# Encoder layer on eight cores: down weights made resident for the last quarter, its down projection done tile by tile, one earlier down pass moved behind the attention

## The edit

- In the list, the pass dn(2, 2), of the third quarter, is put behind the mark `end`: seven of its pieces ahead of the attention transpose aT(3, 3), four behind it, with uT(3, 2) after them.
- The output projection of the last tile starts with the four conv products of both halves and takes the four attention products last.
- The last quarter's down weights don't use the ring. While up(3) runs, the SyncE queue loads all 22 chunks (256 KB each) into the place of the keys, values and queries, and behind them four tiles of the residual; the outputs have a buffer for each tile.
- The last quarter's down projection goes tile by tile: pieces 0 to 6 of tiles 0 and 1, then pieces 7 to 10 of both, then tiles 2 and 3 whole. Tile 0 uses the two PSUM banks of the attention output; the others rotate over six.
- The last tile's normalised rows are made by VectorE, not GpSimd.

```diff
     def wo(w, t):
...
+        if (w, t) == (3, 3):
+
+            for hf in range(2):
+                half(1, "wo", w, t, hf, (4, 5), True, False)
+                half(1, "wo", w, t, hf, (6, 7), False, False)
+            for hf in range(2):
+                half(1, "wo", w, t, hf, (0, 1), False, False)
+                half(1, "wo", w, t, hf, (2, 3), False, True)
+                put(len(weight) - 1, "ln1h", w, t, hf)
...
+    def dn_last(t, lo, hi):
+
+        for hf in range(2):
+            for i in range(lo, hi):
+                half(1, "dl", t, hf, i)
+            if hi == 11:
+                put(len(weight) - 1, "dnh", 3, t, hf)
+        if hi == 11:
+            for kind in ("rs3", "ln2o", "st"):
+                put(len(weight) + 1, kind, 3, t)
...
-            dn(k, j)
-            idle(1)
-            uT(k + 1, j)
-            if j == 2:
+            if (k, j) == (2, 2):
 
                 end = len(weight)
-                aT(k + 1, 3)
+                dn(2, 2, 0, 7)
+                aT(3, 3)
+                dn(2, 2, 7, 11)
+                uT(3, 2)
+            else:
+                dn(k, j)
+                idle(1)
+                uT(k + 1, j)
+                if j == 2:
+                    aT(k + 1, 3)
...
-    for p in range(4):
-        dn(3, p)
+    dn_last(0, 0, 7)
+    dn_last(1, 0, 7)
+    dn_last(0, 7, 11)
+    dn_last(1, 7, 11)
+    dn_last(2, 0, 11)
+    dn_last(3, 0, 11)
...
+        elif key[:3] == ("dn", 3, 0):
+            b = 4 + key[3]
         else:
 
-            b = (6, 7, 0, 1, 2, 3)[(u - tail0) % 6]
+            b = (6, 7, 0, 1, 2, 3)[turn % 6]
+            turn += 1
...
+        AR.top = kt_top
+        AR.limit = qt_end
+        wdt = AR.alloc([NFC, 1024], BF16)
...
-            RING += [("up", w_, u) for u in range(44)] + [("dn", w_, u) for u in range(44)]
+            RING += [("up", w_, u) for u in range(44)] + [("dn", w_, u) for u in range(44) if w_ < 3]
...
                     if q == 3:
                         load_next(("up", w, n))
+                        if w == 3 and n == 1:
+
+                            e.wait_ge(S("pe_pv"), NQB * NKT)
+                        if w == 3 and 2 <= n < 2 + NFC:
+                            e.dma_start(out=wdt[:, n - 2, :], in_=wdn_s[n - 2]).then_inc(S("wdt_in"), 16)
+                        if w == 3 and n == 2 + NFC:
+
+                            e.wait_ge(S("x1_out0"), 16 * 9)
+                            e.wait_ge(S("x1_out1"), 16 * 8)
+                            for t in range(4):
+                                e.dma_start(out=xdl[:, t, :], in_=x1_s[1537 + 128 * t:1665 + 128 * t, :]).then_inc(S("xdl_in"), 16)
...
+            def dn_last(t, hf, i):
+                u = USE[("dn", 3, t, hf)]
+                if (t, hf) == (0, 0):
+                    if i == 0:
+                        e.wait_ge(S("wdt_in"), 16 * NFC)
+                    e.wait_ge(S("gt_rdy"), NFC * 3 + 2 * i + 2)
+                if i == 0:
+                    take(u)
+                for cc in (2 * i, 2 * i + 1):
+                    mm = e.matmul(ps[:, bank(u), :], lhsT=GT[:, cc, t * 128:(t + 1) * 128], rhs=wdt[:, cc, hf * 512:(hf + 1) * 512],
+                                  start=(cc == 0), stop=(cc == NFC - 1))
+                if i == 10:
+                    mm.then_inc(S("pe_f"), 1)
...
+                if i == 16:
+
+                    e.wait_ge(S("u2n_rdy"), 16)
+                    e.wait_ge(S("ln_r2"), 17)
+                    e.wait_ge(S("pe_f"), USE[("uT", 3, 1)] + 1)
+                    e.tensor_scalar(out=u2n[0], in0=x1b[0], scalar1=fmv2[0][:, 0:1], scalar2=frs2[0], op0=ALU.subtract, op1=ALU.mult).then_inc(S("u2n_rdy"), 1)
```

More of the change, by code:

```diff
@@ L205, in wo @@
     def wo(w, t):
[L206 to L209, removed]
+        if (w, t) == (3, 3):
[8 more added lines that the diff above has]
+            for hf in range(2):
+                for part in range(4):
+                    half(1, "wo", w, t, hf, (2 * part, 2 * part + 1), part == 0, part == 3)
+                put(len(weight) - 1, "ln1h", w, t, hf)
         h = len(weight)
@@ L234, in up, with dn @@
                 runs.add(len(weight))
-    def dn(w, p):
+    def dn(w, p, lo=0, hi=11):
         tp, hf = divmod(p, 2)
-        put(len(weight), "xd", w, p)
-        for i in range(11):
+        if lo == 0:
+            put(len(weight), "xd", w, p)
+        for i in range(lo, hi):
             for k in range(2):
                 half(1, "dn", w, p, i, k)
+        if hi < 11:
+            return
         h = len(weight)
@@ L348, in number_uses @@
                 put(kind, w, t)
-        for w, t, hf, part in later("wo", h):
-            if part == 3:
+        for w, t, hf, ks, first, final in later("wo", h):
+            if final:
                 put("wo", w, t, hf)
@@ L359, in number_uses @@
                 put("dn", w, 2 * (p // 2) + k, p % 2)
+        for t, hf, i in later("dl", h):
+            if i == 10:
+                put("dn", 3, t, hf)
     return use
@@ L366, in banks @@
 def banks():
-    bank, count, prev, last, seen = [], [], [], {}, {}
+    bank, count, prev, last, seen, turn = [], [], [], {}, {}, 0
     tail0 = USE[("aT", 3, 3)]
@@ L439, in build_program @@
         ident = AR.alloc([128], BF16)
+        kt_top = AR.top
         kT = AR.alloc([SEQ], BF16)
@@ L442, in build_program @@
         qT = AR.alloc([NQB, 512], BF16)
+        qt_end = AR.top
         qTe = AR.alloc([4, 2], BF16)
@@ L493, in build_program @@
         ao = [AR.alloc([4, 512], BF16) for _ in range(2)]
+        wo_top = AR.top
         wo = AR.alloc([8, 1024], BF16)
@@ L562, in build_program @@
         frs2 = [AR.alloc([1], F32) for _ in range(2)]
+        AR.top = kt_top
+        AR.limit = qt_end
+        wdt = AR.alloc([NFC, 1024], BF16)
+        AR.top = mark_win
+        AR.limit = wo_top
+        xdl = AR.alloc([4, 1024], F32)
+        AR.top = wo_top
+        AR.limit = wo_top + 16384
+        ydl = AR.alloc([4, 1024], F32)
         def mcol(c):
@@ L944, in store @@
                 e.wait_ge(S("y2_rdy"), o + 1)
-                e.dma_start(out=out_d[128 * o:128 * o + 128, :], in_=yd[t % 2]).then_inc(S(f"out{t % 2}"), 16)
+                e.dma_start(out=out_d[128 * o:128 * o + 128, :], in_=ydl[:, t, :] if w == 3 else yd[t % 2]).then_inc(S(f"out{t % 2}"), 16)
             def gated_last(b, cc):
@@ L1136, in take @@
                     e.wait_ge(S("exp_rdy"), NITEM)
+                elif BANK[u] < 6:
+                    e.wait_ge(S("at_on"), 2 * NQB)
                 return bank(u)
@@ L1285, in wo_aT, with wo_mm @@
                 mm.then_inc(S("pe_f"), 1)
-            def wo_mm(w, t, hf, part):
+            def wo_mm(w, t, hf, ks, first, final):
                 u = USE[("wo", w, t, hf)]
                 n = 2 if w == 4 else 128
[L1290 to L1293, removed]
+                if ks[0] == 0 and w < 4:
+                    evacuated(USE[("aT", w, t)])
+                if first:
+                    if w == 4 and hf == 0:
                         e.wait_ge(S("fold"), 8)
@@ L1300, in wo_mm @@
                 c0 = 0 if w == 4 else 2 + 512 * w + 128 * t
-                for k in range(2 * part, 2 * part + 2):
+                for k in ks:
                     if k < 4:
@@ L1305, in wo_mm @@
                         lt = cT[:, k - 4, c0:c0 + n]
-                    mm = e.matmul(ps[:n, bank(u), :], lhsT=lt, rhs=wo[:, k, hf * 512:(hf + 1) * 512], start=(k == 0), stop=(k == 7))
-                if part == 3:
+                    mm = e.matmul(ps[:n, bank(u), :], lhsT=lt, rhs=wo[:, k, hf * 512:(hf + 1) * 512], start=(first and k == ks[0]), stop=(final and k == ks[1]))
+                if final:
                     mm.then_inc(S("pe_f"), 1)
@@ L1373, in filler @@
                     wo_aT(w, t)
-                for w, t, hf, part in later("wo", h):
-                    wo_mm(w, t, hf, part)
+                for w, t, hf, ks, first, final in later("wo", h):
+                    wo_mm(w, t, hf, ks, first, final)
                 for w, t in later("uT", h):
@@ L1383, in filler @@
                     dn(w, p, i, k)
+                for t, hf, i in later("dl", h):
+                    dn_last(t, hf, i)
             done = 0
@@ L1920, in dn_half @@
                 filled(u)
[L1921 to L1925, removed]
+                y, xin = (ydl[:, t, :], xdl[:, t, hs]) if w == 3 else (yd[t % 2], xd[t % 2])
+                if w == 3:
+                    e.wait_ge(S("xdl_in"), 64)
+                else:
+                    e.wait_ge(S(f"xd_in{t % 2}"), 16 * (pn + 1))
+                    if hf == 0 and o >= 2:
+                        e.wait_ge(S(f"out{t % 2}"), 16 * (o // 2))
+                e.scalar_tensor_tensor(out=y[:, hs], in0=xin, scalar=ALPHA, in1=ps[:, bank(u), :], op0=ALU.mult, op1=ALU.add).then_inc(S(bank_sem(u)), 1)
                 e.wait_ge(S(bank_sem(u)), bank_count(u))
-                e.bn_stats(out=f6d[t % 2][:, hf, :], in_=yd[t % 2][:, hs]).then_inc(S(f"xd_free{t % 2}"), 1)
```

(3 more changed lines are left out.)

## What the kernel has to compute

```python
u = adaln_modulate(x, shift1, scale1)
q, k, v, glu = jnp.split(u @ w_in, split_cols, axis=-1)      # 8 query heads, 2 kv heads of 64
attn = rms_norm(gqa_attention(rope(rms_norm(q)), rope(rms_norm(k)), v), attn_out_g)
a, g = jnp.split(glu, 2, axis=-1)
h = layer_norm(depthwise_conv(a * sigmoid(g), conv_dw_w, conv_dw_b))     # width 31
h = rms_norm(silu(h) @ w_conv_pw2, conv_out_g)
x = layer_norm(ALPHA * x + gate1 * (concat([attn, h]) @ w_o), ln1_g, ln1_b)

u = adaln_modulate(x, shift2, scale2)
hf = depthwise_conv(u @ w_up, ffn_dw_w, ffn_dw_b)            # 1024 -> 2 x 2816, width 3
val, gt = jnp.split(hf, 2, axis=-1)
x = layer_norm(ALPHA * x + gate2 * ((gelu(gt) * val) @ w_down), ln2_g, ln2_b)   # 2816 -> 1024
```

## Where the time went without the edit

| | before |
|---|---|
| time, median of 3 (lowest to highest) | 2026.41 us (2014.14 to 2074.78) |
| the profiled execution | 2017.98 us; span of its slowest core (core 2) 2016.4 us |
| spans of the eight cores | 1992.5 to 2016.4 us |
| TensorE busy | 1640.9 us (81%) |
| ScalarE busy (1,024 exponentials: 1030.3 us) | 1453.6 us (72%) |
| VectorE busy | 1113.5 us (55%) |
| chain that ended last: TensorE / VectorE / ScalarE / DMA | 54% / 15% / 9% / 7% |

### One profiled run, no edit

One profiled execution on the slowest core, in us unless ns is written; L12 is line 12 of the kernel. 1 busy time (PEld: TensorE's weight loads), 2 busy tenths in 40 slices (PEclk: granted clock), 3 DMA queues, 4 the chain that ended last, 5 costly groups with the idle time before them and its releaser, 6 DMA issues.

```text
span 2016.4 us, 47253 instructions; the slowest of 8 cores (1992.5 to 2016.4 us)
## 1 busy us (share of the span) xinstructions
PE 1640.9 (81%) x16553; PEld 844.1 (42%) x16774; DVE 1113.5 (55%) x1973; ACT 1453.6 (72%) x1727; POOL 387.2 (19%) x329
## 2 busy tenths in 40 slices
PE   1586775887778778898999988998988999996985
PEld 1464553555444434443334433433433333342432
DVE  2667666344555624456664446766354667454853
ACT  1787766667978887777888868888876888782520
POOL 2255655103633302100000110000111000011220
PEclk9876787789888877888999989999998999998997
DMA  9934421299677603521224531222543222344555
GB/s 213 226 111 147 156 82 45 41 154 134 121 154 167 189 12 124 170 81 53 64 62 119 178 115 62 70 60 57 162 132 116 59 64 69 101 140 143 167 173 188
DMA packets 134198, 235.83 MB, mean 117 GB/s; under 512 B 18576, under 2 KB 75696, under 8 KB 132948
## 3 DMA queue, kind: packets, MB, share of 16 engines
q1 hardware_dynamic: 113668, 186.08, 30.4%
q0 software_dynamic: 20304, 46.71, 12.4%
HBM read 236.41 MB, written 34.09 MB: 134 GB/s over the span
## 4 chain that ended last, share of the span: by engine, by line
PE 54%; DVE 15%; ACT 9%; issue 9%; DMA 7%; POOL 3%; SPq 2%; DVEq 1%; POOLq 0%; ACTq 0%
PE ps L1121 13%; PE ps L1108 13%; PE ps L1348 13%; PE ps L1364 5%; ACT arena L2108 5%; DMA arena<-x_rot 3%; PE ps L1306 2%; DMA arena<-w_ada_p 2%; ACT arena L2003 1%; DMA arena<-wdn_s 1%; PE ps L1165 1%; DVE arena L1888 1%; POOL arena L701 1%; DVE arena L1424 1%; DVE arena L1890 1%
## 5 line engine op out<-in xcount | busy, mean ns | idle before, releaser
L2108 ACT ACTIVATE arena<-ps 128x1024 bf16<-128x1024 f32 x1024 | 1030.3, 1027 | 256.2 <-PE ps L1108 214.8
L1108 PE MATMUL ps<-arena 64*128 64x512 bf16 x2048 | 429.4, 414 | 66.0 <-ACT arena L2108 63.7
L1121 PE MATMUL ps<-arena 128*128 128x65 bf16 x8192 | 455.7, 201 | 26.1 <-DVE arena L1612 19.4
L1121 PEld LDWEIGHTS ps<-arena 128*128 128x128 bf16 x8192 | 327.3, 101 | 287.1 <-issue 286.6
L1348 PE MATMUL ps<-arena 128*128 128x512 bf16 x1302 | 354.8, 387 | 43.7 <-DVE arena L1890 20.2
L1108 PEld LDWEIGHTS ps<-arena 64*128 64x128 bf16 x2048 | 103.4, 94 | 391.8 <-issue 373.8
L1364 PE MATMUL ps<-arena 128*128 128x512 bf16 x653 | 183.1, 393 | 25.0 <-DMA arena<-wdn_s 15.5
L933 POOL DMA_DIRECT2D x_s<-arena x17 | 9.9, 580 | 952.4 <-DVE arena L1822 952.4
L1348 PEld LDWEIGHTS ps<-arena 128*128 128x128 bf16 x1408 | 114.4, 99 | 125.9 <-issue 50.7
L1888 DVE SCALAR_TENSOR_TENSOR arena<-ps,arena 128x511 f32<-128x511 f32 x176 | 131.6, 748 | 20.2 <-ACT arena L2242 5.5
L1890 DVE SCALAR_TENSOR_TENSOR arena<-ps,arena 128x510 f32<-128x510 f32 x176 | 131.7, 749 | 19.4 <-DVE arena L1888 1.4
(11 more groups left out here) (146 smaller groups left out, 1896.5 us busy)
## 6 DMA issues: line engine op xcount, KB each, us to landing
arena<-wup_s SPq DMA_DIRECT2D x220, 256.0 KB, 2.7
arena<-wdn_s SPq DMA_DIRECT2D x176, 256.0 KB, 3.5
arena<-x_rot SPq DMA_DIRECT2D x32, 1024.0 KB, 11.1
wup_s<-w_up_p POOLq DMA_DIRECT2D x4, 2816.0 KB, 29.6
arena<-w_dn_p SPq DMA_DIRECT2D x22, 512.0 KB, 4.9
arena<-w_ada_p POOLq DMA_DIRECT2D x8, 1024.0 KB, 10.8
arena<-x_rot SPq DMA_DIRECT2D x16, 512.0 KB
x_s<-arena POOLq DMA_DIRECT2D x16, 512.0 KB, 5.0
```

The lines of the kernel that those rows point to most:

```text
L1108: mm = e.matmul(ps[:, 2 * (G % 2) + kv, :], lhsT=kT[hp, kt * 128:(kt + 1) * 128], rhs=qT[hp, qb, :], start=True, stop=True)
L1121: mm = e.matmul(ps[:, 4 + kv, j * 65:(j + 1) * 65], lhsT=P[G % NP][:, kv, j * 128:(j + 1) * 128], rhs=Vx[:, kt, kv, :], start=(kt == 0 and ...
L2108: e.activation(out=P[G % NP], in_=ps[:, 2 * (G % 2):2 * (G % 2) + 2, :], func=AF.Exp, scale=0.125).then_inc(S("exp_rdy"), 1)
```

## Measured

Faster: a run takes 1.3% less time than it did.

The changed kernel takes 1993.30 us (median; 2026.41 us before). Its ratio to the kernel before is 0.9866, 95% interval 0.9833 to 0.99. Two of the five executions of each kernel took 3 to 6% longer, those of the changed kernel at a lower granted clock on one die; the ratio and the times of the experiments leave such executions out, and the two medians are then 2018.54 and 1989.19 us. The profiled execution took 1993.3 us; the spans of its cores are 1962.8 to 1991.6 us, and core 1 is the slowest, where it was core 2 before. The spans of single cores scatter by 20 us and more, so stages are compared by their mean over the eight cores. The marks are the starts of instructions as the trace of each core lists them by source line: first and last exponential, first up matmul behind it, last up matmul, end of the span.

The account below looks back on a forecast made before the run. It took TensorE to bound the late attention, and the tail to lack rows, then weights; 7 (moved pass) + 25 (resident weights) + 5 (one tile) - 3 (loads) = 34 us off the profiled 2018 us: 1984 us, range 1966 to 2008.

Parts of the forecast that it names:

- the 3 us allowed for the loads: Tail: loading the resident weights adds 22 x 256 KB to a stretch moving 153 GB/s; 3 us taken off the gain.
- as forecast (38 us): Last down projection: with resident weights the 176 matmuls need 176 x 0.215 = 38 us.
- 427 ns: Last down projection before the change: matmuls taken to be 427 ns apart, besides 13.0 us idle for weights.
- Resident weights: From the up projection's end (1935.4 us) to VectorE's last down half: 64 us become 39 us, a gain of 25 us.
- One tile at the end: Last down half to store, 1999.6 to 2009.4 us: finishing one tile instead of two saves about half, 5 us.
- The way to a slower kernel: Tail: loads starve up and down, up takes some 40 us more, attention gives nothing back; about 2032 us, no separate chance.
- The moved pass: Behind the attention: first up matmul, at 1862.9 us before, some 7 us earlier, the attention's earlier end included.
- (forecast 9): Attention: 44 matmuls of 0.215 us moved out, so it ends some 9 us earlier.
- the pass fills the time in which TensorE waited: Behind the attention: the 44 matmuls fill TensorE's wait for the last attention tile and its normalisation, though not for free.

## Review

### Why the prediction was right about the time and wrong about a step

The time, 1993.3 us (the median of all five executions, and the profiled one), lies in the forecast range of 1966 to 2008 us, 9 us above the 1984 us given as likeliest. The forecast summed 34 us of gain; the ratio of 0.9866 is 27 us of the profiled 2018 us. The direction and the main source were right, one step was wrong, and the other terms were too large. By the rows below the terms came to 1.3 + 21 + 3.9 - 0.3 = 26 us. Three gains were forecast too high, together by 11 us, and the 3 us allowed for the loads, which weren't spent, made up for a part of that; so it is partly luck that the time came within 9 us.

**Main cause of the gain.** TensorE no longer waits for weights in the last down projection. From the last up matmul to the end, the mean of the cores fell from 75.6 to 51.4 us, 24.2 of the 25.2 us that the mean span lost. Before the change TensorE stood 13.0 us waiting for weights there on core 2 (12.7 to 18.9 us on the eight cores), and its down matmuls kept it busy for 46.0 us; with the weights resident all 176 ran in 38.00 us without a wait, as forecast (38 us). The 8 us between 46.0 and 38.00 go with a lower granted clock: 0.83, 0.97 and 0.78 in the three windows from 1940 to 2000 us before (core 2), 1.00 after.

```profile
1940.00:1960.00 20.00, 14.32 (x53) 5.61 (x53) 5.97 (x13) 0.78 (x1) 5.19 (x5) 0.83 0.62 179
1960.00:1980.00 20.00, 14.67 (x66) 6.10 (x65) 9.73 (x13) 2.28 (x5) 1.07 (x2) 0.97 0.86 252
1980.00:2000.00 20.00, 17.48 (x59) 6.83 (x60) 3.20 (x5) 0.00 (x0) 0.06 (x1) 0.78 0.71 240
```

The forecast read 427 ns as the distance of the matmuls before the change. It is the mean length of a matmul's record, which is 379 ns where matmuls follow each other every 216 ns (after); it entered no term of the sum.

With the resident weights kept and the old pairs of tiles put back, this part took 54.9 us. So the tile order is worth 3.5 us, and the other 20.7 us go with the resident weights and what came with them: the residual loaded ahead of the down projection, a buffer for each output tile, the rotation of the PSUM banks. These were not tried apart.

Nor is it shown that the weights had to be resident. In the kernel before, the SyncE queue issues the weights (L781) behind residual loads (L806), and it waited ahead of these 5.3 us for the last gate product (L801) and 6.8 us for VectorE to free the residual's buffers (L804), all on core 2. Its loads:

```profile
1930.32 10.72 SPq L781 DMA_DIRECT2D arena<-wdn_s  x7
1946.57 0.81 SPq L806 DMA_DIRECT2D arena<-x_s  x2
1947.48 11.78 SPq L781 DMA_DIRECT2D arena<-wdn_s  x11
```

Its waits from 1935 to 2000 us:

```profile
SPq L804 <- DVE arena L1927: 6.8, 6, 1.6
SPq L801 <- POOL arena L953: 5.3, 1, 5.3
```

TensorE used up the seven loaded buffers by 1946.7 us and then waited 5.2 us. An estimate: the other 37 weight loads and the eight residual loads, 256 KB each, take 34 us at the 347 GB/s that the changed kernel reached in its up projection, less than the 38 us of matmuls. So the old ring with these waits taken out of its queue is a rival to resident weights that no run tried.

**Resident weights, forecast 25 us.** The term was some 4 us too large, because the end of the up projection had been misread as 1935.4 us. The chain of waits leaves TensorE at 1935.4 us for ScalarE's reading of an earlier unit; the list of the up projection's line has its last matmul start at 1940.2 us. From there to VectorE's last down half it was 59 us, not 64, and 59 - 38 is 21.

**One tile at the end, forecast 5 us.** Before the change two tiles were finished together at the end, after it one. From VectorE's last down half to the store of the last output tile it was 9.85 us before and 5.9 us after, 3.9 us less; putting the pairs of tiles back cost 3.5 us.

**Price of the loads, allowed 3 us.** The up projection took 0.3 us more on the mean (78.1 to 78.4 us), less than the cores differ (77.0 to 79.4 us), though the DMA share was 0.98 at 347 GB/s over 20 us of it. The way to a slower kernel, up units starved by the loads, did not come.

**The moved pass, forecast to bring the first up matmul 7 us earlier. This is the step that failed.** A down pass of 44 matmuls was moved behind the attention to fill TensorE's waiting there. The attention did end earlier by 12.0 us on the mean (forecast 9). But the stretch from the last exponential to the first up matmul grew from 35.9 to 47.3 us, so up began 1813.7 + 35.9 - 1801.0 - 47.3 = 1.3 us earlier. Putting the pass back into the attention, with the rest of the change kept, gave a stretch of 35.1 us and a time ratio of 0.9821 (0.9774 to 0.9868) against 0.9866 (0.9833 to 0.99): no loss. The forecast that the pass fills the time in which TensorE waited was the wrong step, since TensorE waited 16.3 us there before and 17.8 us after (core 1).

**Why the pass filled nothing.** Two things stood in the way, one behind the other: a bank and the weights.

- The pass's PSUM bank was held by the third tile's output projection, which VectorE emptied 6.5 us after TensorE had run out of attention work. With free banks the pass started at once, but the stretch came to 49.9 us: it then waited 5.7 us for weights, and the next pass 4.9 us.
- The weights were late because SyncE issues in order, and ahead of them stood a residual load that waited 15.3 us for VectorE's statistics, and then a wait of 8.1 us that guarded no load. Inside the attention such waits cost nothing: from 1300 to 1790 us (core 1) SyncE stood at them six times, up to 15.0 us, and TensorE waited for no weights. Behind the attention TensorE used up the ring's seven buffers in 6.2 us. With only these two waits taken from SyncE's queue the wait for weights vanished on core 1 (at most 1.3 us on any other) and the stretch was 43.9 us, the bank wait left in it.
- With free banks, the output projection ahead of a transpose, and the queue freed, the stretch was 37.8 us, 2 us more than before the change and with 44 matmuls (9.5 us) more in it; TensorE idled 11.3 us there on the mean of the cores, against 16.6 us before the change and 17.7 us with it. The ratio was 0.9806 (0.9733 to 0.988), the mean span 1970.0 us over three executions against 1976.8 us of the changed kernel. With the same banks and list, and the queue as it was, the stretch was 46.8 us. So the pass can fill a part of the idle time, and it was the order of SyncE's queue, 9.0 us of the stretch, that kept it from doing so once the banks were free.

My first theory for the longer stretch, that the third tile's normalisation held the stretch by way of its transpose, fell: with the transpose moved behind the last output projection the stretch stayed at 46.8 us, and TensorE waited for weights.

The Trainium skill, on its page "DMA: Bandwidth & Descriptors", section "Issuing engines are not separate DMA queues", says that starting DMAs from several engines saves only the time that the sequencer takes to start them, "which is usually small relative to the DMA itself". The trace agrees on that time: the residual load occupied SyncE for 0.35 us. What moving it to GpSimd's queue saved here was another thing, the wait of 15.3 us ahead of it, which held up the weight loads behind it.

What stays open: which part of the 20.7 us needs the weights to be resident, and how much of the 6.1 us better stretch between the run with the queue alone freed (43.9 us) and the run with all three edits (37.8 us) is due to the banks and how much to the list's order.

### What to carry to other kernels

Before work is moved into idle time, check for each of its inputs (buffer, bank, weights) when it is there in the new place, and by which queue it is sent: an in-order queue that issues prefetches must hold no wait for a slow engine ahead of them. A buffer ring that covers such a wait at a slow pace of use doesn't at a fast one. And read the end of a stage from the list of its instructions, not from the chain of waits, which leaves an engine where another was last released.

### What the runs showed that I had not expected

Two streams of loads together, at a DMA share of 0.98 (347 GB/s over 20 us), cost the up projection that depended on one of them no more than its scatter, 0.3 us of 78 us, with buffers loaded seven units ahead.

A wait cost more than its length. Behind waits of 4.9 and 5.7 us for weights 16 down matmuls took 6.10 and 6.56 us, and 3.62 us in the run where the pass met no such wait; in the changed kernel the granted clock stood at 0.50 in the four microseconds behind a wait of 6.5 us.
